# Two more sets of weight sums made during the input projection, four fewer half sets in the first pair of the feed-forward stage

### Which function is being tuned?

```python
proj = h @ w_in                                  # computed in 23 units of 128
o, conv_state, S = deltanet_mixer(proj, ...)     # convolution over q/k/v, then a gated recurrence
                                                 # per-head gates come from the a and b columns of proj
sw_o = sink_attention(...)
h = layer_norm(ALPHA * h + concat(o, sw_o) @ w_o)
f = square(relu(h @ w_ff1)) @ w_ff2              # 1024 -> 4096 -> 1024
y = layer_norm(ALPHA * h + f)
```

### What was edited?

Ten whole sets are made in the projection (VectorE's loop now takes units 2 to 11 with a set behind each convolution) and twelve half sets in place of sixteen in the first pair, one in every 4 units (8 ticks). The tenth set's sums stand in VectorE's program after the convolution of unit 11 and ahead of the gates of unit 12. Its stores stand in the sync queue ahead of the gate stores.

```diff
+EARLY_SETS = 10
...
         for k in range(2):
-            step(Tile(CONV_UNITS // 2 - 1, k, False), conv_unit=True, summed=k == 0)
+            step(Tile(CONV_UNITS // 2 - 1, k, False), conv_unit=True, summing=True, summed=True)
         load(Tile(AB_UNIT // 2, 2, False))
-        sp.wait_ge(parts_moved, 128 * FT // 4)
+        store_sums(Tile(CONV_UNITS // 2, 0, False))
+        sp.wait_ge(parts_moved, 128 * EARLY_SETS)
...
-        with dve.Fori(1, CONV_UNITS // 2 - 1) as i:
+        with dve.Fori(1, CONV_UNITS // 2) as i:
             for k in range(2):
                 step(Tile(i, k, True))
                 add_parts(Tile(i, k, True))
-        for k in range(2):
-            step(Tile(CONV_UNITS // 2 - 1, k, False))
...
-    HALF_SETS, PARTS_FROM, PARTS_EVERY, PARTS_KEPT = 2 * UNITS_M, 9, 3, 4
+    HALF_SETS, PARTS_FROM, PARTS_EVERY, PARTS_KEPT = 4 * UNITS_M - 2 * EARLY_SETS, 9, 4, 5
...
-            return io[tensor][q, UNITS_M + n // 2][:, n % 2 * KQ:n % 2 * KQ + KQ, :]
+            return io[tensor][q, EARLY_SETS + n // 2][:, n % 2 * KQ:n % 2 * KQ + KQ, :]
...
-            if not b and phase == DOWN and here == 2:
+            if not b and phase == DOWN and here == 3:
                 store_sums(HALF_SETS - 1)
             if not b and phase == DOWN and here == 6:
                 for p in range(2):
-                    sp.wait_ge(parts_out[p], 64 * UNITS_M)
+                    sp.wait_ge(parts_out[p], 32 * HALF_SETS)
...
-                        act.wait_ge(parts_out[p], 64 * UNITS_M)
+                        act.wait_ge(parts_out[p], 32 * HALF_SETS)
...
-                if 0 <= n < HALF_SETS and at in (0, 2):
+                if 0 <= n < HALF_SETS and at in (1, 3):
+                    add_parts(n, at - 1)
                     add_parts(n, at)
-                    add_parts(n, at + 1)
```

### What did one profiled run look like?

One profiled execution on the slowest core, in us unless ns is written; L12 is line 12 of the kernel. 1 busy time (PEld: TensorE's weight loads), 2 busy tenths in 40 slices (PEclk: granted clock), 3 DMA queues, 4 the chain that ended last, 5 costly groups with the idle time before them and its releaser, 6 DMA issues.

```text
span 2663.8 us, 50342 instructions
## 1 busy us (share of the span) xinstructions
PE 2539.5 (95%) x18020; PEld 2418.5 (91%) x18020; DVE 1771.9 (67%) x3509; ACT 1295.5 (49%) x2918; POOL 492.8 (19%) x1201
## 2 busy tenths in 40 slices
PE   5799998998999999999899999999999999999996
PEld 4799998997788888888799899999999999999996
DVE  6665541003666677667568967967976876886897
ACT  4422241123444554444364765556575556576552
POOL 4301111214355556555200000000000000000000
PEclk9899999998999999999999999999999999999998
DMA  5368634224344433444379874445455445546442
GB/s 203 129 192 260 236 128 105 81 89 147 92 120 117 117 99 104 118 114 116 123 249 312 298 252 141 136 145 175 149 163 177 135 142 158 170 162 190 138 136 89
DMA packets 256725, 413.55 MB, mean 155 GB/s; under 512 B 81428, under 2 KB 165588, under 8 KB 253716
## 3 DMA queue, kind: packets, MB, share of 16 engines
q1 hardware_dynamic: 236964, 408.85, 48.8%
q10 hardware_dynamic: 19584, 2.36, 0.6%
HBM read 307.81 MB, written 103.33 MB: 154 GB/s over the span
## 4 chain that ended last, share of the span: by engine, by line
PE 76%; DVE 5%; issue 2%; ACT 1%; DMA 1%; ACTq 1%; SPq 0%; POOLq 0%; POOL 0%; DVEq 0%
PE a_inv L148 5%; PE a_inv L149 5%; PE a_inv L150 5%; PE a_fr L148 5%; PE a_fr L150 5%; PE a_fr L149 5%; PE a_wide_prod_pair L148 5%; PE a_wide_one_one L148 5%; PE a_wide_one_one L150 5%; PE a_wide_one_one L149 5%; PE a_wide_prod_pair L150 4%; PE a_wide_prod_pair L149 4%; PE a_wide_prod_pair L2042 2%; PE a_wide_one_one L2004 1%; PE a_fr L1919 1%
## 5 line engine op out<-in xcount | busy, mean ns | idle before, releaser
L1215 ACT ACTIVATE c_w_hi<-c_raw 128x512 fp32r<-128x512 f32 x672 | 422.7, 630 | 419.6 <-PE a_fr L150 190.1
L1316 DVE TENSOR_TENSOR c_w_lo<-c_raw,c_w_hi 128x512 fp32r<-128x512 f32 x672 | 464.4, 692 | 220.3 <-ACT c_w_hi L1215 215.4
L148 PE MATMUL a_inv<-c_t_hi,c_w_hi 128*128 128x348 f32 (+1 forms) x984 | 318.2, 323 | 6.1 <-DVE c_w_lo L1316 4.0
L148 PE MATMUL a_fr<-c_t_hi,c_w_hi 128*128 128x348 f32 (+1 forms) x984 | 316.7, 322 | 2.9 <-DVE c_w_lo L1316 2.8
L149 PE MATMUL a_inv<-c_t_lo,c_w_hi 128*128 128x348 f32 (+1 forms) x984 | 316.1, 321 | 0.0
L150 PE MATMUL a_inv<-c_t_hi,c_w_lo 128*128 128x348 f32 (+1 forms) x984 | 315.9, 321 | 0.0
L150 PE MATMUL a_fr<-c_t_hi,c_w_lo 128*128 128x348 f32 (+1 forms) x984 | 315.4, 321 | 0.0
L149 PE MATMUL a_fr<-c_t_lo,c_w_hi 128*128 128x348 f32 (+1 forms) x984 | 315.2, 320 | 0.0
L2731 POOL TENSOR_TENSOR b_lane_t<-b_lane_a,b_lane_n 128x60 f32<-128x60 f32 (+24 forms) x558 | 161.7, 290 | 191.6 <-DMA b_lane_a<-scratch_at_lanes 149.3
L148 PEld LDWEIGHTS a_inv<-c_t_hi,c_w_hi 128*128 128x128 f32 x984 | 185.4, 188 | 8.4 <-DVE c_w_lo L1316 5.3
L148 PEld LDWEIGHTS a_fr<-c_t_hi,c_w_hi 128*128 128x128 f32 x984 | 184.8, 188 | 4.1 <-DVE c_w_lo L1316 4.0
(11 more groups left out here) (343 smaller groups left out, 5958.1 us busy)
## 6 DMA issues: line engine op xcount, KB each, us to landing
c_raw<-scratch_w_sum SPq DMA_DIRECT2D x192, 512.0 KB, 3.7
c_raw<-in_w_ff SPq DMA_DIRECT2D x144, 512.0 KB, 3.5
scratch_proj<-a_row SPq DMA_DIRECT2D x22, 1152.0 KB, 5.5
a_parts<-in_w_ff SPq DMA_DIRECT2D x32, 512.0 KB
scratch_w_sum<-a_parts SPq DMA_DIRECT2D x32, 512.0 KB
c_parts<-in_w_ff SPq DMA_DIRECT2D x64, 256.0 KB, 4.1
scratch_w_sum<-c_parts SPq DMA_DIRECT2D x64, 256.0 KB, 5.7
b_qkv<-scratch_proj SPq DMA_DIRECT2D x18, 768.0 KB, 6.2
```

Source lines behind the costliest of these rows:

```text
L148: pe.matmul(out, w_hi, x_hi, start=first, stop=False)
L1215: act.activation(w_hi[:, number % 2, ks, :], raw[:, p, ks, :], ACT.Copy).then_inc(w_hi_done, 1)
L1316: dve.tensor_tensor(w_lo[:, number % 2, ks, :], raw[:, p, ks, :], w_hi[:, number % 2, ks, :].bitcast(F32), ALU.subtract).then_inc(w_lo_don ...
```

### What were the times without the change?

| | |
|---|---|
| time, median of 3 | 2666.44 us (2663.87 to 2669.43) |
| profiled execution | 2665.61 us, its span 2663.8 us |
| TensorE busy | 2539.5 us, 95% |
| VectorE busy | 1771.9 us, 67% |
| ScalarE busy | 1295.5 us, 49% |
| a_parts operations on VectorE (whole sets) | 32, 1225 ns each |
| c_parts operations on VectorE (half sets) | 64, 692 ns each (median) |
| DMA | 413.55 MB, mean 155 GB/s |

### What happened to the run time?

Change in run time: +0.20%.

The changed kernel took 2672.64 us (median of 20 runs, 2669.38 to 2677.81), the kernel before 2667.44 us beside it: ratio 1.0020, 95% interval 1.0014 to 1.0027, so some 5 us slower. The profiled execution of the changed kernel took 2671.01 us, with a span of 2669.2 us, 5.4 us longer than the span before.

A forecast was written before the change was run, and what follows sets the result against it. The prediction took TensorE to bound the kernel at both places, except where VectorE holds it up. It summed -4 us (first pair) and +14 us (projection) to +10 us, about 2676 us, range 2669 to 2682.

The forecast's parts named there:

- Four fewer half sets in the first pair give back 4 us: First pair's up phase, products 3 and 4: 5 half sets become 3.5, freeing VectorE time on the path, -4 us.
- TensorE has no slack at the gates: Projection, unit 13: TensorE already waits 2.2 us for ScalarE's evacuation after the gates, so a later gate chain delays everything.
- The tenth set starts near 383 us and ends near 388 us, and the gate chain moves by 13 us: Projection: the first gate operation, at 373.10 us before, stands behind the tenth set; chain end (390.95) moves some 13 us.
- The ninth set pushes the convolution of unit 11 by 5 us: Projection: ninth set starts at about 359 and ends at 364 us, pushing that convolution (358.68 before) back by 5 us.
- A clock that falls in the idle time costs 1 us: Projection: TensorE's clock falls while it idles, about 1 us, counted within the projection's +14 us.
- The prediction's price for the whole projection: Projection: gate chain some 13 us later plus about 1 us for the clock, +14 us.
- the total of +10 us: Whole kernel: -4 us in the first pair and +14 us in the projection, about 2676 us; chance of slower 0.74.

### Why was the prediction right, and which of its terms were not?

The changed kernel took 2672.64 us where 2676 us was forecast, some 5 us more than the kernel before in place of 10. The main cause of the measured loss is VectorE's program order in the projection: the tenth set's four sums, which wait for loads that land late, stand ahead of the gate operations, and the ninth set's sums can hold up the last convolution (of unit 11), which the gates wait for too. Without the tenth set's four VectorE operations, its loads and stores kept, the kernel took 2666.92 us against 2679.37 us for the changed kernel on the same chip, 12.5 us less. In the profiles of these two, 5.6 us of the difference lie in the projection's units (483.3 against 488.9 us, from TensorE's first to its last matmul of them into one bank) and 6.1 us in the mixing stage behind them, where TensorE ran less at its lower clock. Why the clock there goes with sums made so far ahead of it isn't shown.

Over eight profiles the length of the units follows the first gate operation: delays of 0, 0.1, 2.5, 6.1, 7.4, 13.0 and 14.3 us against the kernel before go with 0, 0.6, 3.4, 5.1, 4.4, 10.3 and 10.7 us.

- **Four fewer half sets in the first pair give back 4 us.** Right in size. With eight sets in the projection as before and twelve half sets in the first pair (the sums of two sets left out) the kernel took 2662.27 us against 2666.26 us, ratio 0.9982 (0.9973 to 0.9991). All profiles with twelve half sets have an up phase of that pair 3.0 to 4.5 us shorter than the 233.5 us before. VectorE is the limit in the middle of the phase (up to 19.4 of 20 us busy both before and after): in four windows of 20 us there TensorE issued 474 matmuls after the change against 447 before, and at some 127 to a window the 27 more are 4.3 us. The working was a little off. The prediction counted 5 half sets before and 3.5 after in two of the seven products; the traces have 20 and 16 of their operations there (100 to 167 us into the phase), four to a half set, so 5 and 4, and at 0.69 us each that is 2.8 us. The rest was won around these two products. Fewer sums and their wider spacing weren't tried apart.
- **TensorE has no slack at the gates.** Right for the wait: TensorE waited 2.2 us for ScalarE's evacuation of unit 13 before the change, and 8.1 and 15.0 us in two profiles after it. The wait grew by 5.9 and 12.8 us, as the end of the gate chain did, counted from the start of the units (5.9 and 12.7 us). The units themselves grew by 4.4 and 10.7 us, a little less, and TensorE's later wait for the next stage's first load shrank from 2.1 us to 1.0 us and to nothing.
- **The tenth set starts near 383 us and ends near 388 us, and the gate chain moves by 13 us.** This is the step that was mis-sized for the execution first profiled, and right for the second: the set ended at 382.3 and at 389.5 us, and the chain moved by 5.9 and 12.7 us. The estimate took the 24.1 us from one set to the next out of a single pair; the average over the first eight sets of the same trace is 23.6 us. It is 23.5 to 23.7 us in seven of the eight profiles and 23.0 us in the changed kernel's first, against a unit of 22.9 us. Over the sets the difference adds up to whether they fall before or behind the evacuation of their unit.
- **The ninth set pushes the convolution of unit 11 by 5 us.** It depends on the same rhythm. In the first profile it wasn't pushed at all: the set ended at 358.3 us and the convolution waited for ScalarE until 360.4. In the second it started as the set ended, 3.4 us late when counted from the start of the units. With the tenth set's sums left out it was 6.1 us late, and with no other push the units were 5.1 us longer.
- **A clock that falls in the idle time costs 1 us.** The size and the place were missed. The units of the changed kernel had 10.2 us at the lower level in the first profile, as before the change, and 20.5 us in the second. The clearest loss was at the last tile of the mixing stage, 900 us later: 17 and 20 us at the lower level in the two profiles against 7 us before, and 3.5 and 6.7 us more from the projection to the feed-forward stage. All three profiles with the tenth set's sums on VectorE have 17 to 20 us there; of the five others, four have 3 to 7 us and one has 17 us (nine sets, the ninth behind the convolution), with units nearly as short as before, 478.8 against 478.2 us. So it can happen without the change. But where the changed kernel took 2679.37 us, its five runs had a mean granted clock of 0.975 to 0.977, and the 21 runs of the kernel before on that chip 0.979 to 0.983. How the change would bring this about is open.

The prediction's price for the whole projection was 14 us. With the projection's part of the change alone (ten sets there, sixteen half sets in the first pair) the kernel was 18 us slower, on the chip where the whole change made it 13 us slower. So the total of +10 us lies between the two measured differences of the same kernel, +5 us (1.0014 to 1.0027) and +13 us (1.0033 to 1.0060). For the first of these, the one that was predicted, it is in part luck. In its profile the projection cost 4.4 us in place of 14, and this was partly made up by 3.5 us in the mixing stage that were not foreseen, and by a start of the units that was 1.7 us later (it lies between 154.2 and 158.3 us in the eight profiles, for no reason that was found). Why the sets land later in one session than in another wasn't settled; nor is it shown which of the runs without a profile had which rhythm. The order of the ninth set alone, ahead of or behind the convolution, tried with the tenth left out, made no difference in the times (2664.09 and 2664.05 us); it landed early enough there to push by only 2 us.

The Trainium skill, "TensorE: Matmul & The Clock Gate", part 1, says that TensorE's clock is at one of two levels according to how busy the engine has been, and that the number of matmuls at the lower one differs from run to run of the same kernel. The rows agree as far as they go: 17 us and 20 us in two executions of the same code.

### What carries over to other kernels?

Work that is moved to an engine with idle time isn't free ahead of the instruction that the next stage waits for. VectorE took its operations in program order in every timeline here, so a filler that waited for a transfer made everything after it wait too. Look at what follows the last filler, not at the engine's busy share: VectorE had 9.9 us idle ahead of the last convolution and 5.8 us ahead of the first gate operation, and yet two sets of 5 us put there stretched one wait of TensorE from 2.2 us to as much as 15.0 us. Where filler and stage have nearly the same period (23.0 to 23.7 and 22.9 us), their order drifts, and one trace shows only one of the cases.

### What did the runs show of the hardware that was not expected?

The same code, measured in two sessions, differed by 1.0020 (1.0014 to 1.0027) and 1.0046 (1.0033 to 1.0060) from the kernel before, intervals that don't meet. In the one trace of each, the tenth set's sums could start at 377.3 and at 384.5 us, when its 2 MB of loads had landed. And a low clock in a stretch far behind the change went with 3 to 7 us more in a profiled time, about as much as the first measured difference.
